# A state-space stage: each group's norm inside the next group, first output tiles row tile by row tile, the norm's factor by transposition

## The chip, the cores and the metric

The kernel runs on one core of one Trainium2 chip. The metric is the device time of one execution in microseconds (us), and below it the span from the first to the last instruction in the profile. Engines: PE is TensorE (matmuls), PEld its weight loads, DVE is VectorE, ACT is ScalarE, POOL is GpSimd, SP is SyncE, which here only issues DMAs. TensorE is granted one of two clocks, 1.2 or 2.4 GHz; the profile gives it as a share of 2.4 GHz.

## The reference, cut to what matters

The program is four blocks of two models on a sequence of 512 positions and a width of 1024: attention, MLP, convolution, MLP, then a state-space mixer, a gated convolutional feed-forward block, latent attention and a second feed-forward block. The change is inside the state-space mixer alone:

```
zxbcdt = x @ in_proj
z, xbc, dt = the three parts;  xbc = silu(causal_conv(xbc));  xs, B, C = its parts
for each of 8 groups g, with 4 heads of 64 channels each:
    y[g] = chunked scan of (xs, dt, A, B, C) + D * xs[g]
    y[g] = y[g] * silu(z[g])
    y[g] = y[g] * rsqrt(mean(y[g] * y[g]) + eps) * norm_g      # over the group's 256 channels
mix = y @ out_proj                                            # 2048 -> 1024
```

## The kernel before

Activations lie transposed: channels on the 128 partitions, 512 positions along the free axis, so a tensor of 1024 channels is eight row tiles of 128x512. Every fp32 operand of a matmul is split into a high and a low part, and `product` issues three matmuls for one product: high by high, high by low, low by high. A weight slab (1024x128, 512 KB) comes by DMA into a ring of slots (`load_slabs` on SP, which waits until the slab that had the slot is multiplied). ScalarE rounds it to the high part (`Split.hi`, L458), POOL subtracts to get the low part (`Split.lo`, L466), and TensorE waits for `lo_done`. In this stage the ring has five slots, and the splits run three slabs ahead (`hi_after`, `lo_after`). Their place in the program order of ScalarE and POOL is written out by hand.

The groups are done in two halves of four, `Ssd` with `half` 0 and 1. After each half a `Dense` multiplies that half's 1024 channels by its part of `out_proj` into `acc`, eight output tiles of one slab (24 matmuls) each. One engine's program for a group is `body(i, group, ahead, norm)`: `group` does group i, `ahead` projects group i+1 (six slabs: B, C, two of x, two of z), `norm` finishes the norm of group i-1. The first half projects the second half's first group too, so its last group has a next one, and the second half's last group has none.

On TensorE a body is: `cb_products`; projection 0 of the next group (`project`); `group_spread` of the group before; and for each head k `decays(k)`, projection k+1, `outputs(k)`; then `turn_x` and projection 5 and `group_sums(i,1)`. `outputs(k)` waits for the three low parts of that head's weights (`w_lo`), which come from a chain: `head_exps` (L1983, ScalarE), `weights` (L2073, VectorE), `w_high` (L1989, ScalarE) and the low parts (L2078, VectorE). In between, the next group's convolution runs: `scaled` (L1940, ScalarE), `taps` (L2086, VectorE), `gate` (ScalarE), `silu` (L2096, VectorE).

The norm of a group: two squares on ScalarE (`y_square`, L2003), sums by matmuls with a column of ones (`group_sums`, L1875), `group_var` (L2134, VectorE), the power -0.5 on POOL (L2209), `group_diag` (L2138, VectorE: the identity times the factor, 128x512), `group_spread` (L1881: ones times that diagonal, which brings the factors to all partitions), `group_norm` (L2147, VectorE, two tiles), `y_high` (L2008, ScalarE), `y_low` (L2154, VectorE). `y_copy`, which fetches a head's output on ScalarE, waits until the `y_low` of the group before is done. `Dense` waits row tile by row tile for `y_low` in its first output tile; a tile's eviction (`acc_done`) frees its PSUM bank.

The programs of a body on ScalarE and VectorE, around the change:

```
# ScalarE, head k: head_exps; [k == 0: y_high(i-1)]; w_high; gate(i+1,k); scaled(i+1,k+1); hi_after; y_copy
# VectorE: select; taps(i+1,0); group_norm(i-1); head k: weights; [k == 0: y_low(i-1)]; silu(i+1,k); taps(i+1,k+1)
```

## Time and profile before

| | us |
|---|---|
| median of 3 runs (lowest to highest) | 2998.5 (2998.38 to 3003.95) |
| the profiled execution's own time | 3004.9 |
| its span | 3003.1 |
| mean granted clock of TensorE | 0.943 |
| TensorE busy | 2775.8 (92%) |
| VectorE, ScalarE, POOL busy | 1456.8, 1108.4, 1031.3 |
| state-space stage, first and last group sums, in the span | 1406.8 and 1846.7 |

Times in the rows are microseconds from the start of the span. In a timeline a row has start, duration, engine, line, operation, out<-in, and how many instructions were merged (x3); in brackets stands how long the engine had been idle and whose work ended that. TensorE's matmuls are pipelined, so the time of one is the distance to the next start, not the duration shown.

### The profile page before, as it was taken

How to read it: one execution, taken by the hardware profiler on the slowest of the kernel's cores; microseconds unless marked ns; L12 is line 12 of the kernel's file. 1: busy time of each engine (PE TensorE's matmuls, PEld its weight loads, DVE VectorE, ACT ScalarE, POOL GpSimd, SP SyncE). 2: the span in 40 equal slices, each digit the busy share in tenths (PEclk: the TensorE clock that was granted, in tenths of full speed). 3: DMA queues.
4: the chain of work that ended last, by engine and by line, in shares of the span. 5: the costliest groups of instructions: out<-in, count | busy, mean ns of one | idle time of the engine just before them, and what ended most of it. 6: DMA issues, size and time to landing. Idle time of an engine off the chain costs nothing.

```text
span 3003.1 us, 31271 instructions
## 1 busy us (share of the span) xinstructions
PE 2775.8 (92%) x12746; PEld 2283.0 (76%) x12746; DVE 1456.8 (49%) x2075; ACT 1108.4 (37%) x1826; POOL 1031.3 (34%) x479
## 2 busy tenths in 40 slices
PE   4998899998999999978999997799998799899997
PEld 4887688887887888857777775588887687788886
DVE  2666351433434415166774764364363565463353
ACT  3444242332223324224652653243242344243332
POOL 2232244342443534422323222144443113244441
PEclk9998899999999999979999997799998799899998
DMA  3121133332332333311212211133322012133321
GB/s 114 49 58 43 56 98 94 96 98 63 105 93 73 95 98 98 93 49 50 64 57 70 64 51 36 33 105 90 107 82 77 23 30 64 43 112 88 108 82 59
DMA packets 430719, 223.05 MB, mean 74 GB/s; under 512 B 10160, under 2 KB 427952, under 8 KB 430576
## 3 DMA queue, kind: packets, MB, share of 16 engines
q1 hardware_dynamic: 430576, 221.05, 25.7%
q8 instruction: 101, 1.65, 0.2%
q14 instruction: 42, 0.34, 0.0%
HBM read 218.93 MB, written 2.10 MB: 74 GB/s over the span
## 4 chain that ended last, share of the span: by engine, by line
PE 82%; DVE 11%; ACT 3%; issue 2%; POOL 1%; SPq 1%; DMA 0%; POOLq 0%; ACTq 0%; DVEq 0%
PE ps L492 25%; PE ps L493 25%; PE ps L494 25%; PE ps L712 3%; DVE xT L2073 2%; DVE tmp L2086 2%; DVE bl L2078 1%; PE ps L723 1%; PE ps L937 1%; PE ps L1875 1%; ACT xT L1983 0%; ACT tmp L1940 0%; PE ps L990 0%; ACT wh L458 0%; SPq L444 0%
## 5 line engine op out<-in xcount | busy, mean ns | idle before, releaser
L466 POOL TENSOR_TENSOR wl<-stg,wh 128x1024 fp32r<-128x1024 f32 (+4 forms) x447 | 1002.4, 2249 | 1644.6 <-ACT wh L458 1644.3
L492 PE MATMUL ps<-hh,wh 128*128 128x512 f32 (+1 forms) x2104 | 841.4, 400 | 49.8 <-POOL wl L466 21.7
L493 PE MATMUL ps<-hl,wh 128*128 128x512 f32 (+1 forms) x2104 | 829.9, 394 | 0.0
L494 PE MATMUL ps<-hh,wl 128*128 128x512 f32 (+1 forms) x2104 | 828.9, 394 | 0.0
L458 ACT ACTIVATE wh<-stg 128x1024 fp32r<-128x1024 f32 (+4 forms) x447 | 434.6, 981 | 376.4 <-DMA stg<-in_ffn_down 107.9
L492 PEld LDWEIGHTS ps<-hh,wh 128*128 128x128 f32 (+1 forms) x2104 | 398.9, 190 | 155.0 <-issue 57.9
L494 PEld LDWEIGHTS ps<-hh,wl 128*128 128x128 f32 (+1 forms) x2104 | 398.3, 189 | 89.1 <-issue 2.2
L492 PE MATMUL ps<-bh,wh 128*128 128x512 f32 x1184 | 465.1, 393 | 0.0
L493 PE MATMUL ps<-bl,wh 128*128 128x512 f32 x1184 | 462.9, 391 | 0.0
L494 PE MATMUL ps<-bh,wl 128*128 128x512 f32 x1184 | 462.6, 391 | 0.0
L493 PEld LDWEIGHTS ps<-hl,wh 128*128 128x128 f32 (+1 forms) x2104 | 398.8, 190 | 83.6 <-issue 2.1
L492 PEld LDWEIGHTS ps<-bh,wh 128*128 128x128 f32 x1184 | 224.1, 189 | 47.8 <-issue 1.0
L493 PEld LDWEIGHTS ps<-bl,wh 128*128 128x128 f32 x1184 | 224.0, 189 | 47.3 <-issue 1.0
L494 PEld LDWEIGHTS ps<-bh,wl 128*128 128x128 f32 x1184 | 223.6, 189 | 46.7
L492 PE MATMUL ps<-bh 128*128 128x512 f32 (+4 forms) x368 | 127.6, 347 | 39.3 <-DVE bl L2078 15.6
L664 DVE TENSOR_TENSOR bl<-tmp,bh 128x512 fp32r<-128x512 f32 x64 | 139.9, 2186 | 48.0 <-ACT bh L652 48.0
L1386 DVE SCALAR_TENSOR_TENSOR tmp<-ps,vec,tmp 128x511 f32<-128x511 f32 x88 | 66.0, 750 | 177.7 <-ACT tmp L1371 177.3
L588 DVE TENSOR_TENSOR acc<-acc,ps 128x512 f32<-128x512 f32 x40 | 27.5, 687 | 224.2 <-PE ps L494 224.2
L712 PEld LDWEIGHTS ps<-con,tmp 128*128 128x128 f32 x552 | 102.0, 281 | 41.7 <-issue 29.2
L1371 ACT ACTIVATE tmp<-ps,vec 128x512 f32<-128x512 f32 x88 | 67.8, 772 | 173.2 <-PE ps L494 172.9
L712 PE MATMUL ps<-con,tmp 128*128 128x1 f32 x552 | 99.5, 311 | 33.2 <-ACT tmp L701 33.2
L493 PE MATMUL ps<-bl,bh 128*128 128x512 f32 (+4 forms) x368 | 124.1, 337 | 0.0
(255 smaller groups left out, 2865.7 us busy)
## 6 DMA issues: line engine op xcount, KB each, us to landing
stg<-in_ffn_up SPq DMA_DIRECT2D x88, 512.0 KB, 3.8
stg<-in_mlp_w_up SPq DMA_DIRECT2D x64, 512.0 KB, 4.1
stg<-in_mlp_w_down SPq DMA_DIRECT2D x64, 512.0 KB, 3.9
stg<-in_ssd_in_proj SPq DMA_DIRECT2D x48, 512.0 KB, 3.9
stg<-in_attn_w_qkv SPq DMA_DIRECT2D x24, 512.0 KB, 3.8
stg<-in_conv_w_in SPq DMA_DIRECT2D x24, 512.0 KB, 3.8
stg<-in_ffn_down SPq DMA_DIRECT2D x32, 384.0 KB, 3.4
stg<-in_ffn_down SPq DMA_DIRECT2D x32, 320.0 KB, 3.1
```

The lines of the kernel that those rows point to most:

```text
L458: act.activation(wh[:, slab.slot, w], stg[:, slab.slot, w], ACT.Copy).then_inc(s.hi_done, 1)
L466: pool.tensor_tensor(wl[:, slab.slot, w], stg[:, slab.slot, w], wh[:, slab.slot, w].bitcast(F32), ALU.subtract).then_inc(s.lo_done, 1)
L492: pe.matmul(po, lh, rh, start=start, stop=False)
L493: pe.matmul(po, lh, rl, start=False, stop=False)
L494: return pe.matmul(po, ll, rh, start=False, stop=stop)
L664: dve.tensor_tensor(tile(bl, 4 * i + t), tmp[:, 2 + t % 2, :], tile(bh, 4 * i + t).bitcast(F32), ALU.subtract).then_inc(s.hid_lo, 1)
L712: end = pe.matmul(ps[:, 7, b:b + 1], src[:, b * P:(b + 1) * P], ones[:, 0:1], start=j == 0 and b == 0, stop=j == self.n - 1, skip_group_ch ...
L723: pe.matmul(ps[:, self.bank, :], ones, diag[:], start=True, stop=True).then_inc(s.bc_done, 1)
L1371: act.activation(tmp[:, 3 * u + n, :], ps[:, 2 * u + n, :], ACT.Identity, bias=v("ffn_b", 2 * i + (self.b0 + n * FFN_T + u)), scale=self.t ...
L1386: dve.scalar_tensor_tensor(y[:, 1:T], x[:, 0:T - 1], self.taps(n, 1, i, u), y[:, 1:T], ALU.mult, ALU.add).then_inc(s.ffn_tap, 1)
L2073: dve.scalar_tensor_tensor(self.decay[:, row, w], self.decay[:, row, w], dt, cb[:, row, w], ALU.mult, ALU.mult).then_inc(s.w_done, 1)
L2086: op = dve.scalar_tensor_tensor(y[:, d:T], x[:, 0:T - d], self.conv_col(i, n, 3 - d), y[:, d:T], ALU.mult, ALU.add)
```

## The change

It moves the steps of a group's norm to other places in the four engines' programs, replaces the way the factor is spread, and starts the first output tiles earlier.

- The factor: `group_diag` goes. `group_spread` transposes each of the factor's four columns, read as a broadcast 128x128 operand, into the four quarters of the bank.
- TensorE: `group_sums(i,1)` moves from the end of body i behind projection 0 of body i+1; `group_spread` moves into projection 1, ahead of its fifth row tile.
- VectorE: `group_var` of the group before comes behind `select`; `group_norm` moves behind the first head's `weights`, just ahead of `y_low`.
- ScalarE: `y_high` moves behind `hi_after` of head 0.
- POOL: the power comes at the start of a body instead of between the splits of its end.
- Output tiles: `Dense.together` multiplies the first four (first half) or three (second half) output tiles row tile by row tile. In the second half its steps are spread over the last group's heads (`fill`), in the first half they stand around the last group's sums and spread. The output tiles' PSUM banks change, and some slabs are split earlier.

```diff
+        def together(self, pe):
+            for n in range(self.early):
+                pe.wait_ge(s.lo_done, self.st.at(n, 0) + 1)
+            for j in range(DT_):
+                self.ready(pe, j)
+                for n in range(self.early):
+                    slab = slabs[self.st.at(n, 0)]
+                    w = slice(j * P, (j + 1) * P)
+                    end = product(pe, ps[:, self.banks[n], :], wh[:, slab.slot, w], wl[:, slab.slot, w],
+                                  self.xh[:, j, :], self.xl[:, j, :], j == 0, j == DT_ - 1)
+                    if j == DT_ - 1:
+                        end.then_inc(s.multiplied, 1)
+                yield j
...
             for i in loop(pe, st.iters):
-                for t in range(self.tiles):
-
-                    pe.wait_ge(s.acc_done, self.tiles * i + (SEED + self.before + t - self.ring + 1))
+                for t in range(self.early, self.tiles):
+
+                    ring = t - self.banks.index(self.banks[t]) or DT_ if self.early else self.ring
+                    pe.wait_ge(s.acc_done, self.tiles * i + (SEED + self.before + t - ring + 1))
...
         def group_spread(self, pe, i):
-            pe.wait_ge(s.y_diag, i + self.g0 + 1)
-            pe.matmul(ps[:, 7, :], ones, diag[:], start=True, stop=True).then_inc(s.y_bc, 1)
+            pe.wait_ge(s.y_rstd, i + self.g0 + 1)
+            for b in range(TB):
+                end = pe.transpose(ps[:, 7, b * P:(b + 1) * P], orstd[:, b:b + 1].to_broadcast([P, P]), ident)
+            end.then_inc(s.y_bc, 1)
...
         def tensor(self, pe):
+            out = self.out.together(pe)
+
+            def fill(steps):
+                for _ in range(steps):
+                    next(out, None)
+
             def body(i, group, ahead, norm=False):
                 if group:
                     self.cb_products(pe, i)
                 if ahead:
                     self.project(pe, i + 1, 0)
                 if norm:
-                    self.group_spread(pe, i - 1)
+                    self.group_sums(pe, i - 1, 1)
                 for k in range(HPG):
                     if group:
                         self.decays(pe, i, k)
+                    spread = norm and k == 0
                     if ahead:
-                        self.project(pe, i + 1, k + 1)
+                        self.project(pe, i + 1, k + 1,
+                                     (lambda j: self.group_spread(pe, i - 1) if j == 4 else None) if spread else None)
+                    elif spread:
+                        fill(1)
+                        self.group_spread(pe, i - 1)
+                        fill(1)
+                    elif group:
+                        fill(2 if k == 1 else 1)
                     if group:
                         if k == 3:
                             self.group_sums(pe, i, 0)
@@ -1912,8 +1951,6 @@
                 if ahead:
                     self.turn_x(pe, i + 1)
                     self.project(pe, i + 1, 5)
-                if group:
-                    self.group_sums(pe, i, 1)
...
             body(3, True, self.i0 == 0, True)
-            self.group_spread(pe, 3)
             if self.i0 == 0:
                 pe.wait_ge(s.x_lo, 2 * (self.g0 + 4) + 2)
+                fill(2)
+            self.group_sums(pe, 3, 1)
+            fill(1 - self.i0)
+            self.group_spread(pe, 3)
+            fill(DT_)
...
@@ -2017,8 +2058,6 @@
                 for k in range(HPG):
                     if group:
                         self.head_exps(act, i, k)
-                        if norm and k == 0:
-                            self.y_high(act, i - 1)
                         self.w_high(act, i, k)
                     if ahead:
                         self.gate(act, i + 1, k)
@@ -2029,10 +2068,14 @@
                         else:
                             self.z_gates(act, i + 1, 0)
                         hi_after(act, self.st, k + 1, i + 1 - self.i0)
+                    if norm and k == 0:
+                        self.y_high(act, i - 1)
                     if group:
                         if k == 3:
                             self.y_square(act, i, 0)
                         self.y_copy(act, i, k)
+                        if i == 3 and k == 1 and not ahead:
+                            split.hi(act, self.out.st.first + self.out.st.ring)
                 if ahead:
                     self.x_high(act, i + 1)
                 if group:
@@ -2040,6 +2083,8 @@
                 if ahead:
                     self.z_gates(act, i + 1, 1)
                     hi_after(act, self.st, 5, i + 1 - self.i0)
+                if i == 3 and ahead:
+                    split.hi(act, self.out.st.first + self.out.early)
...
@@ -2158,14 +2196,15 @@
             def body(i, group, ahead, norm=False):
                 if group:
                     self.select(dve, i)
+                if norm:
+                    self.group_var(dve, i - 1)
                 if ahead:
                     self.taps(dve, i + 1, 0)
-                if norm:
-                    self.group_norm(dve, i - 1)
                 for k in range(HPG):
                     if group:
                         self.weights(dve, i, k)
                         if norm and k == 0:
+                            self.group_norm(dve, i - 1)
                             self.y_low(dve, i - 1)
 
                         if k == 2:
@@ -2182,12 +2221,9 @@
                     self.x_low(dve, i + 1)
                 if group:
                     self.skip_and_gate(dve, i, 1)
-                    self.group_var(dve, i)
                 if ahead:
                     self.keep_x(dve, i + 1)
                     self.z_silus(dve, i + 1, 1)
-                if group:
-                    self.group_diag(dve, i)
...
+            self.group_var(dve, 3)
...
                 lo_after(pool, self.st, 5, 0)
             for i in range(4):
                 ahead = i + 1 - self.i0 < self.st.iters
-                if ahead:
-                    lo_after(pool, self.st, 4, i + 1 - self.i0)
-                pool.wait_ge(s.y_var, i + self.g0 + 1)
-                pool.tensor_tensor(orstd, ovar, half4, ALU.pow).then_inc(s.y_rstd, 1)
+                if i > 0:
+                    self.group_power(pool, i - 1)
                 if ahead:
                     lo_after(pool, self.st, 5, i + 1 - self.i0)
+                else:
+                    split.lo(pool, self.out.st.first + self.out.st.ring)
+            if self.i0 == 0:
+                split.lo(pool, self.out.st.first + self.out.early)
+            self.group_power(pool, 3)
+
+        def group_power(self, pool, i):
+            pool.wait_ge(s.y_var, i + self.g0 + 1)
+            pool.tensor_tensor(orstd, ovar, half4, ALU.pow).then_inc(s.y_rstd, 1)
...
                 kind = ("residual", None, True) if half == 0 else ("add", "sums")
-                d = add(Dense(st_ssd[half][1], bh, bl, 1, ssd.ready, *kind))
+                d = ssd.out = add(Dense(st_ssd[half][1], bh, bl, 1, ssd.ready, *kind))
+                d.begin(*((4, (3, 4, 5, 6, 3, 4, 5, 6)), (3, (0, 1, 2, 3, 4, 5, 6, 0)))[half])
```

## Rows read from the trace of the kernel before

**Rows 1.** The page: engines (busy, share, instructions), one group of instructions, DMA issues.

```profile
PE 2775.8 (92%) x12746; PEld 2283.0 (76%) x12746; DVE 1456.8 (49%) x2075; ACT 1108.4 (37%) x1826; POOL 1031.3 (34%) x479
...
L664 DVE TENSOR_TENSOR bl<-tmp,bh 128x512 fp32r<-128x512 f32 x64 | 139.9, 2186 | 48.0 <-ACT bh L652 48.0
...
stg<-in_ssd_in_proj SPq DMA_DIRECT2D x48, 512.0 KB, 3.9
```

**Rows 2.** Timeline of TensorE in a steady group of the first half.

```profile
1461.60 1.05 PE L1875 MATMUL ps<-con,tmp 128*128 128x1 f32 x8 [2.63 <-ACT tmp L2003]
...
1480.48 1.02 PE L1881 MATMUL ps<-diag,con 128*128 128x512 f32 x2
...
1482.38 0.44 PE L492 MATMUL ps<-hh,wh 128*128 128x512 f32 x1
...
1488.57 0.44 PE L492 MATMUL ps<-bh 128*64 128x512 f32 x1 [0.49 <-DVE bl L2078]
...
1490.37 0.45 PE L1853 MATMUL ps<-bh,cr 128*128 128x512 f32 x1
...
1491.46 0.45 PE L492 MATMUL ps<-hh,wh 128*128 128x512 f32 x1
...
1496.97 0.40 PE L492 MATMUL ps<-bh 128*64 128x512 f32 x1
```

**Rows 3.** Stretches: length, busy PE PEld DVE ACT POOL, granted clock, DMA.

```profile
1462.56:1465.98 3.42, 3.42 (x15) 2.55 (x16) 0.00 (x0) 0.01 (x1) 0.91 (x1) 0.50 0.00 0
...
1801.30:1847.40 46.10, 26.70 (x110) 20.83 (x108) 24.43 (x43) 19.32 (x40) 3.44 (x3) 0.68 0.04 12
```

**Rows 4.** TensorE's waits in the last group: total, times, longest.

```profile
PE ps L492 <- DVE bl L2078: 11.1, 3, 4.4
```

**Rows 5.** Timeline of ScalarE in the steady group, and at the first half's end.

```profile
1485.16 0.63 ACT L2008 ACTIVATE bh<-tmp 128x512 fp32r<-128x512 f32 x1
...
1488.12 0.78 ACT L1940 ACTIVATE tmp<-ps,vec 128x512 f32<-128x512 f32 x1
1488.79 1.05 ACT L458 ACTIVATE wh<-stg 128x1024 fp32r<-128x1024 f32 x1
...
1584.28 1.05 ACT L458 ACTIVATE wh<-stg 128x1024 fp32r<-128x1024 f32 x1
```

**Rows 6.** Timeline of POOL in the steady group.

```profile
1474.52 2.39 POOL L466 TENSOR_TENSOR wl<-stg,wh 128x1024 fp32r<-128x1024 f32 x1
...
1489.92 2.66 POOL L466 TENSOR_TENSOR wl<-stg,wh 128x1024 fp32r<-128x1024 f32 x1 [5.02 <-ACT wh L458]
```

**Rows 7.** Timeline of VectorE in the steady group.

```profile
1474.59 2.88 DVE L2138 TENSOR_TENSOR diag<-con,sm 128x512 f32<-128x512 f32 x1 [0.30 <-POOL sm L2209]
...
1488.43 0.69 DVE L2154 TENSOR_TENSOR bl<-xT,bh 128x512 fp32r<-128x512 f32 x1
...
1489.63 0.69 DVE L2096 SCALAR_TENSOR_TENSOR tmp<-tmp 128x512 f32<-128x512 f32 x1
...
1492.46 1.93 DVE L2073 SCALAR_TENSOR_TENSOR xT<-xT,stg,cb 128x512 f32<-128x512 f32 x4
1494.31 1.62 DVE L2078 TENSOR_TENSOR bl<-xT,bh 128x512 fp32r<-128x512 f32 x3
```

**Rows 8.** The eight transposes of x alone: length, busy PE PEld, granted clock, DMA.

```profile
1465.73:1466.66 0.93, 0.93 (x8) 0.93 (x8) 0.87 0.06 18
```

**Rows 9.** Timeline of TensorE at the end of the first half.

```profile
1583.58 0.95 PE L1875 MATMUL ps<-con,tmp 128*128 128x1 f32 x8
1588.84 2.08 PE L1881 MATMUL ps<-diag,con 128*128 128x512 f32 x2 [4.31 <-DVE diag L2138]
1589.92 1.42 PE L492 MATMUL ps<-bh,wh 128*128 128x512 f32 x1
```

**Rows 10.** Timeline of TensorE at the end of the second half.

```profile
1845.22 1.87 PE L1875 MATMUL ps<-con,tmp 128*128 128x1 f32 x8 [2.92 <-ACT tmp L2003]
...
1850.23 1.42 PE L492 MATMUL ps<-bh,wh 128*128 128x512 f32 x1
```

**Rows 11.** Timeline of VectorE at the end of the second half.

```profile
1852.71 0.69 DVE L2154 TENSOR_TENSOR bl<-xT,bh 128x512 fp32r<-128x512 f32 x1
```

More of the change, by code:

```diff
@@ L277, in program @@
         y_rstd = new("y_rstd")
-        y_diag = new("y_diag")
         y_bc = new("y_bc")
@@ L548, in __init__, with begin, bank_of @@
             self.sq0 = tally("acc_sq", DT_) if gather == "squares" else 0
+        early = 0
+        def begin(self, count, banks):
+            self.early, self.banks = count, banks
+        def bank_of(self, t):
+            return self.banks[t] if self.early else self.bank + t % self.ring
+        def together(self, pe):
[11 more added lines that the diff above has]
+                yield j
         def tensor(self, pe):
@@ L558, in tensor @@
                         pos = t * self.parts + q
-                        multiply(pe, st, pos, i, ps[:, self.bank + t % self.ring, :], self.xh, self.xl, x0, first=q == 0,
+                        multiply(pe, st, pos, i, ps[:, self.bank_of(t), :], self.xh, self.xl, x0, first=q == 0,
                                  last=q == self.parts - 1,
-                                 ready=(lambda j, x0=x0: self.ready(pe, x0 + j)) if t == 0 else None)
+                                 ready=(lambda j, x0=x0: self.ready(pe, x0 + j)) if t == 0 and not self.early else None)
                         x0 += st.slabs[pos][0]
@@ L583, in vector @@
                     j = self.tiles * i + t
-                    m, po = tile(acc, j), ps[:, self.bank + t % self.ring, :]
+                    m, po = tile(acc, j), ps[:, self.bank_of(t), :]
                     if self.kind == "copy":
@@ L1819, in __init__, with project @@
             self.st, self.g0, self.i0, self.steps = st, GROUPS // 2 * half, half, steps
-        def project(self, pe, i, pos):
+        def project(self, pe, i, pos, between=None):
             j = i + self.g0
@@ L1828, in project @@
                 pe.wait_ge(s.sc_conv, 4 * j + (SEED + max(0, pos - 2)))
-            multiply(pe, self.st, pos, i - self.i0, ps[:, pos % 3, :], hh, hl, 0)
+            multiply(pe, self.st, pos, i - self.i0, ps[:, pos % 3, :], hh, hl, 0, ready=between)
         def cb_products(self, pe, i):
@@ L2134, in group_var @@
             dve.tensor_scalar(ovar, ps[:, 7, 0:4], 1.0 / (2 * P), LN_EPS, ALU.mult, ALU.add).then_inc(s.y_var, 1)
-        def group_diag(self, dve, i):
-            dve.wait_ge(s.y_rstd, i + self.g0 + 1)
-            dve.tensor_tensor(diag[:].rearrange("p (b t) -> p b t", b=TB),
-                              ident.rearrange("p (a t) -> p a t", a=1).to_broadcast([P, TB, P]),
-                              orstd.rearrange("p (b a) -> p b a", a=1).to_broadcast([P, TB, P]),
-                              ALU.mult).then_inc(s.y_diag, 1)
         def group_norm(self, dve, i):
```

## The prediction

> **What bounds the kernel now.** I read the page first, then the state-space stretch group by group, then TensorE's timeline through one group, and only then the other engines at the places where TensorE waits. The page says that TensorE is busy for 92% of the span [rows 1]; whatever makes TensorE wait, or shortens its list, moves the end. In a steady group (the second of the first half) its list has no hole but two. It waits 0.49 us before the first head's output products, for VectorE's last low part, and 2.63 us before the first group sums, for ScalarE's square [rows 2]. From the same rows I take the lengths: one projection (24 matmuls) 1496.97 - 1491.46 = 5.51 us, so 0.23 us a matmul; one head's outputs 1490.37 - 1488.57 = 1.80; one head's decays 1491.46 - 1490.37 = 1.09. The reader is also to see what an idle TensorE costs afterwards. Right behind the 2.63 us wait the granted clock is 0.50 for 3.42 us, that is 1.2 GHz [rows 3], so 1.7 us of work is lost on top of the wait. The last group, which has no next group to project, is the other weak place: of 46.1 us only 26.7 are busy, at a mean clock of 0.68 [rows 3], and three waits for low parts make up 11.1 us [rows 4].
>
> The change has four parts: the order inside a steady group, the factor, and the two ends of the halves.
>
> **The steady group.** Five groups have both a group before them to norm and one after them to project: three in the first half, two in the second. On TensorE group_sums moves from the end of a group behind the next one's first projection; that is neutral. The matter is where the norm's own steps now stand. On ScalarE, y_high(i-1) moves from ahead of w_high to behind scaled(i+1,1) and behind the split of a weight slab. On VectorE, y_low(i-1) stays ahead of silu(i+1,0) and taps(i+1,1), and weights of head 1 come after these. So head 1's low parts now hang on the end of projection 1. I add up from that end (1482.38 + 5.51 = 1487.89 in the old trace):
> ScalarE starts scaled 0.23 later, the split 0.67 after that, and the split takes 1.05 [rows 5], in all 1.95. POOL starts its own subtraction for that slab 0.08 behind it and takes 2.39 [rows 6], to 4.42. y_high comes after the split on ScalarE and takes 0.63 [rows 5], so y_low is ready only when POOL is already running. Does VectorE run beside POOL? The diag multiply, which reads two SBUF tiles and runs beside POOL's subtraction, takes 2.88 us [rows 6, 7]. L664, the same subtraction of two SBUF tiles into 128x512 as y_low, has a mean of 2.19 us in the MLPs, where POOL subtracts at the same times [rows 1], against 0.69 for y_low in the old place [rows 7]. So I let y_low wait for POOL's end. Two of them at a spacing of 0.60 bring it to 5.62. From the start of silu to the end of head 1's low parts the old trace has 1494.31 + 1.62 - 1489.63 = 6.30 [rows 7], which gives 11.9.
> TensorE meanwhile has outputs(0), decays(1) and projection 2: 1.80 + 1.09 + 5.51 = 8.40. It then waits 3.5 us for outputs(1), where it now waits for nothing: in the old order the low parts end at 1495.93, 1.04 before they are wanted [rows 2, 7]. I take 3.4, since outputs(0) starts a little late. A wait of this length is followed by the half clock, as the 2.63 us one is; +1.7. Queued behind y_low on VectorE are silu, taps and weights; behind y_copy(0) on ScalarE, which waits for both y_low, are the exponentials of head 1, but they have silu and taps to hide in, 1492.46 - 1489.63 = 2.8 us [rows 7].
>
> On locks the Trainium skill's page "SBUF — State Buffer", section "SBUF: two separate sides", says that a VectorE op with two SBUF inputs and a GpSimd op that reads SBUF take the shared port pair as an exclusive lock, so that the later one fully blocks. By that rule the wait is the 3.4 us above; if the two ran side by side it would be the lower bound worked out next. The rows on diag and L664 agree with the rule.
>
> Bounds of this wait. Without a block, the second y_low ends 0.63 + 0.63 + 0.69 after the split's 1.95, at 3.9, and head 1's low parts at 10.2: a wait of 1.8, and perhaps no half clock. Above: the half clock could last twice as long, +1.7.
>
> Savings in such a group: the 0.49 us wait before outputs(0) mostly goes (0.45), because group_norm no longer stands ahead of weights. The first weights op now meets POOL's earlier subtraction instead, so I don't count the rest of that lead.
>
> **The factor by transposition.** The two diag matmuls occupy TensorE for about 1482.38 - 1480.48 - 1.09 = 0.81 us [rows 2]; diag itself is on VectorE, where it costs the steady group nothing, since VectorE then waits for the next projection. Four transposes replace them. Eight of the turning of x take 0.93 us [rows 8], so four take 0.46: -0.4 in each group. A broadcast stationary operand is not in the trace; bounds 0 and -0.8. The Trainium skill, "TensorE: Matmul & The Clock Gate", section "Part 4: PE-mode transpose", gives about 275 ns for one inside a kernel. By that, as an estimate, four cost 1.1 us, more than the diag matmuls, and the sum would rise by 0.65 in each group; the 0.93 us for eight here is less than half of that, so it is left aside.
> Sum for a steady group: -0.4 - 0.45 + 3.4 + 1.7 = +4.25, of which I take off 0.2, as head 1's delay lets the later wait for the square shrink a little: about +4, and five times +20.
>
> **End of the first half.** Old: the sums at 1583.58, 4.31 us idle for diag, two diag matmuls at the half clock, first output matmul at 1589.92: 6.3 us [rows 9]. New: the early four tiles ask at their first step for the low parts of all four slabs. The third slab's split on ScalarE follows z_gates, which follows the last projection: 1584.28, 1.05 us [rows 5]; the fourth comes behind it. POOL then has two subtractions in a row: 1584.28 + 1.05 + 0.08 + 2 x 2.39 = 1590.2, or 6.6 us of idle TensorE from 1583.58, where the old order needed the low part of one slab that was long there. After it nothing waits: 24 matmuls cover the sums' chain through VectorE and POOL, row tiles 3 to 5 (36 matmuls, 8.2 us) cover norm, high and low. So 6.6 + 0.9 sums + 0.46 = 8.0 instead of 6.3: +1.7. Then a new wait: slab 5 can only be loaded when the first tile ends, and all four end within 2.1 us, so that four loads start almost together. One load alone lands in 3.9 us [rows 1]; with 1.05 for the split and 2.39 for POOL slab 5 is ready 7.4 to 10 us after tile 0's end, while TensorE has 3 x 0.69 + 5.51 = 7.6 us. I take +2 (bounds 0 and 2.5). Together +3.7.
>
> **End of the second half.** Row tiles 0 to 5 of three tiles, 54 matmuls or 12.3 us, move into the last group's waits, which have 11.1 us by [rows 4]. What is left begins later than before: from the sums at 1845.22 to the first y_low's end (1852.71 + 0.69) the old trace has 8.2 us [rows 10, 11]; diag and its matmuls' saving take off 1.0 to 1.3, so 7.0, where the old output began after 5.0 [rows 10]. Net -12.3 + 2.0 = -10.3. Inside the last group I count nothing: fuller heads 0 and 1 gain clock, while the splits of two more slabs stand on ScalarE ahead of head 2's exponentials (2 x 1.05) and their POOL parts (2 x 2.39) meet head 2's weights. Bounds -4 and +5.
>
> **Sum**: +20 + 3.7 - 10.3 = +13.4 us on the profiled execution's 3004.9 us (span 3003.1). Its time lies 6.4 above the median of the three runs, 2998.5, and I put the difference on that: 3012 us.
>
> **Rivals.**
> (a) Forecast, chance 0.55: as above, with 5 x (2.5 to 5.5), first end 1 to 6, second end -14 to -6: about 3002 to 3024.
> (b) VectorE is not held by POOL, or the clock stays up after the wait: per steady group 1.8 - 0.85 = +1, so +5 + 3.7 - 10.3 = -1.6, 2997 us; no change. For it: no row has y_low itself beside POOL. Against it: L664. Chance 0.18.
> (c) The other side: the change does what it says, and head 1's low parts still come in time. It is decided by whether projection 1's end plus 11.9 us can shrink to 8.4 + 0: the slack is 1.04 us today, so y_low would have to be done within about 2 us of projection 1. Then -0.85 in five groups, -4.3 + 3.7 - 10.3 = -11: 2987 us, or 2980 with the last group's better clock. For it: VectorE has idle stretches in every group. Against it: the program order on ScalarE. Chance 0.2.
> (d) Worse: the half clock after outputs(1) lasts into head 2 and the last group's splits cost their upper bound: 5 x 5.7 + 3.7 - 10.3 + 5 = +27, 3026 us. Chance 0.07.
> About 0.2% (6 us) is what a measurement of this kernel can tell from no change. From (a) to (d): slower 0.59, same 0.2, faster 0.21. The range that leaves out most of (d) and the far half of (c) is 2985 to 3022; (a) alone has 3002 to 3024.
>
> **What the profile after would show.** In each of five groups a TensorE wait of 3 to 3.5 us before outputs(1), released by VectorE's low part, followed by a granted clock of 0.50; the first y_low at over 2 us instead of 0.69; four transposes in about 0.46 us; 6.6 us of idle before the first early matmul of the first half, released by POOL; a wait of some 2 us for slab 5; the last output of the second half some 10 us earlier from the last group's start. The prediction is wrong if outputs(1) starts without a wait, or if the early tiles of the first half start at once.

## The result and the profile after

The changed kernel takes 3013.15 us in the median of five runs, the kernel before 2998.5 us beside it: a ratio of 1.0044 [1.0029, 1.0058], slower by 0.44%. On a second chip the same two gave 3012.08 and 3002.86 us, 1.0037 [1.0025, 1.005]. The profiled execution took 3011.4 us (span 3009.6), 6.5 us more than the profiled one of before. That one, at 3004.9 us, lies near the top of what the kernel before takes from execution to execution (2997.8 to 3005.1 us), and the code ahead of the state-space stage, which the change does not touch, took 3.3 us less in the changed kernel's profiled execution. Within the stage the two profiled executions differ by 10.4 us.

The page of the changed kernel first, its engines:

```profile
PE 2772.6 (92%) x12762; PEld 2282.6 (76%) x12762; DVE 1459.9 (49%) x2067; ACT 1106.5 (37%) x1826; POOL 1031.4 (34%) x479
```

Busy times are those of [rows 1] within 4 us. What is new is in the waits. TensorE's largest between 1357 and 1904 us (total, times, longest), for low parts of weights, for squares and for POOL's low parts of slabs:

```profile
PE ps L491 <- DVE bl L2123: 24.9, 9, 6.4
PE ps L1898 <- ACT tmp L2044: 20.5, 9, 3.1
PE ps L491 <- POOL wl L465: 7.1, 2, 6.5
```

The same in the kernel before, between 1357 and 1900 us:

```profile
PE ps L1875 <- ACT tmp L2003: 23.9, 9, 2.9
PE ps L492 <- DVE bl L2078: 15.6, 10, 4.4
PE ps L1881 <- DVE diag L2138: 8.7, 3, 4.3
```

The waits for low parts of weights grew from 15.6 to 24.9 us, those for POOL are new, those for diag are gone.

Where did the time go? Stretches of the kernel before: a steady group, and the last group with the second half's output, each from its first matmul to the end (columns as in [rows 3]).

```profile
1473.02:1527.89 54.87, 51.76 (x264) 42.24 (x264) 40.11 (x64) 33.28 (x60) 15.70 (x7) 0.97 0.21 58
1800.84:1896.50 95.66, 74.51 (x306) 59.38 (x305) 44.52 (x64) 29.30 (x50) 23.95 (x11) 0.80 0.17 50
```

The same two stretches of the changed kernel, and between them four short ones: the clock behind three waits for head 1's low parts or for the square, one of which (1559.30) is not followed by the half clock of [rows 3], and around the end of the wait at the first half's end:

```profile
1472.17:1532.14 59.97, 54.59 (x265) 44.91 (x264) 42.36 (x63) 33.05 (x59) 15.31 (x7) 0.91 0.20 53
...
1441.75:1445.15 3.40, 3.40 (x17) 3.02 (x15) 2.42 (x4) 2.94 (x4) 1.19 (x1) 0.50 0.00 0
...
1520.32:1527.14 6.82, 6.82 (x29) 5.73 (x29) 0.70 (x2) 1.78 (x3) 1.41 (x1) 0.50 0.11 30
...
1559.30:1562.70 3.40, 3.40 (x23) 2.86 (x24) 2.46 (x4) 2.17 (x3) 0.39 (x1) 1.00 0.00 1
...
1595.35:1602.18 6.83, 5.07 (x12) 4.04 (x13) 0.00 (x0) 0.00 (x0) 1.51 (x1) 0.50 0.00 0
...
1819.03:1903.55 84.52, 68.92 (x317) 56.16 (x315) 45.11 (x61) 30.01 (x51) 24.63 (x11) 0.88 0.20 56
```

The last stretch is 11.1 us shorter. The steady group is 5.1 us longer, at a lower mean clock. The four steady groups without output tiles are longer by 3.5, 5.1, 3.6 and 5.2 us, the group with the first half's output by 6.1. The first group of each half is 1.1 and 0.9 us shorter, mostly since its last sums (0.8 us) now stand in the next group; with the last stretch this makes up the 10.4 us.

TensorE in that steady group, with its two waits and the four transposes, then the first half's end and the last group:

```profile
1484.28 0.60 PE L1905 MATMUL ps<-con,sm 128*128 128x128 f32 x4
1484.63 0.48 PE L491 MATMUL ps<-hh,wh 128*128 128x512 f32 x1
...
1499.28 0.44 PE L491 MATMUL ps<-bh 128*64 128x512 f32 x1 [3.23 <-DVE bl L2123]
...
1519.88 1.55 PE L1898 MATMUL ps<-con,tmp 128*128 128x1 f32 x8 [2.15 <-ACT tmp L2044]
...
1597.11 0.77 PE L491 MATMUL ps<-bh,wh 128*128 128x512 f32 x1 [6.55 <-POOL wl L465]
...
1628.92 0.47 PE L491 MATMUL ps<-bh,wh 128*128 128x512 f32 x1 [0.59 <-POOL wl L465]
...
1823.89 0.63 PE L1876 MATMUL ps<-bh,cr 128*128 128x512 f32 x1 [2.02 <-DVE bh L2106]
...
1849.67 0.69 PE L491 MATMUL ps<-bh 128*64 128x512 f32 x1 [6.37 <-DVE bl L2123]
```

The other engines of the changed kernel at these places, VectorE first. In the steady group they are the norm's low parts, silu and head 1's low parts; in the last group select and head 2's weights.

```profile
1489.95 2.46 DVE L2192 TENSOR_TENSOR bl<-xT,bh 128x512 fp32r<-128x512 f32 x1 [1.20 <-ACT bh L2049]
1492.33 0.68 DVE L2192 TENSOR_TENSOR bl<-tmp,bh 128x512 fp32r<-128x512 f32 x1
1492.93 0.68 DVE L2141 SCALAR_TENSOR_TENSOR tmp<-tmp 128x512 f32<-128x512 f32 x1
...
1497.61 1.62 DVE L2123 TENSOR_TENSOR bl<-xT,bh 128x512 fp32r<-128x512 f32 x3
...
1820.86 2.62 DVE L2106 TENSOR_SCALAR bl<-wh,gmask 128x512 fp32r<-128x512 f32 x1
...
1843.35 4.72 DVE L2118 SCALAR_TENSOR_TENSOR xT<-xT,stg,cb 128x512 f32<-128x512 f32 x4 [5.51 <-ACT xT L2024]
```

POOL's subtractions beside them: of the steady group, the first half's end, the last group's start and its head 2.

```profile
1489.47 2.39 POOL L465 TENSOR_TENSOR wl<-stg,wh 128x1024 fp32r<-128x1024 f32 x1 [5.32 <-ACT wh L457]
...
1592.22 4.64 POOL L465 TENSOR_TENSOR wl<-stg,wh 128x1024 fp32r<-128x1024 f32 x2 [10.63 <-ACT wh L457]
...
1820.85 2.35 POOL L465 TENSOR_TENSOR wl<-stg,wh 128x1024 fp32r<-128x1024 f32 x1 [12.23 <-ACT wh L457]
...
1841.88 5.12 POOL L465 TENSOR_TENSOR wl<-stg,wh 128x1024 fp32r<-128x1024 f32 x2 [16.98 <-ACT wh L457]
```

ScalarE in the steady group: the slab's split, and behind it the two high parts of the norm.

```profile
1488.35 1.05 ACT L457 ACTIVATE wh<-stg 128x1024 fp32r<-128x1024 f32 x1
1489.29 0.62 ACT L2049 ACTIVATE bh<-xT 128x512 fp32r<-128x512 f32 x1
```

The reader is to see the chain of the prediction in its order: split 1488.35, y_high 1489.29, POOL already running at 1489.47, y_low from 1489.95 to 1492.41, after POOL's end at 1491.86, and head 1's outputs at 1499.28. The y_low that took 0.69 us in [rows 7] has 2.46. At the end of the first half the two subtractions end at 1596.86 and TensorE starts 0.25 us later, in place of the 4.31 us for diag in [rows 9].

### The profile page after: what moved, and what is told of

Its sections match the earlier page's. It is cut to its first block, busy times and chain, and to the rows that moved or that the text cites. A ratio compares the mean times of both kernels' runs of the same rounds, so it can differ in the third digit from the quotient of the medians.

```text
span 3009.6 us, 31292 instructions
## 1 busy us (share of the span) xinstructions
PE 2772.6 (92%) x12762; PEld 2282.6 (76%) x12762; DVE 1459.9 (49%) x2067; ACT 1106.5 (37%) x1826; POOL 1031.4 (34%) x479
## 4 chain that ended last, share of the span: by engine, by line
PE 85%; DVE 8%; ACT 3%; issue 2%; POOL 1%; SPq 1%; DMA 0%; POOLq 0%; ACTq 0%; DVEq 0%
PE ps L491 26%; PE ps L492 26%; PE ps L493 26%; PE ps L735 3%; DVE xT L2118 1%; DVE tmp L2131 1%; PE ps L746 1%; ACT wh L457 1%; PE ps L960 1%; PE ps L1876 1%; DVE bl L2123 1%; DVE bl L2192 1%; PE ps L1898 1%; PE ps L1013 0%; POOL wl L465 0%
## 5 line engine op out<-in xcount | busy, mean ns | idle before, releaser
L491 PE MATMUL ps<-bh 128*128 128x512 f32 (+4 forms) x368 | 127.2, 346 | 48.6 <-DVE bl L2123 24.9
```

The lines of the kernel that those rows point to most:

```text
L491: pe.matmul(po, lh, rh, start=start, stop=False)
```

## The experiments

Every time stands beside the kernel before on the same chip; three chips were used, on which that took 3002.2, 3002.9 and 3002.5 us. Of these three the changed kernel itself ran on one (the control), so most distances from it below compare two chips. Lengths of groups are those of the profiled executions. Code ahead of the state-space stage is the same in all of them, and yet it ended between 1357.6 and 1363.8 us from run to run: differences of a few us between two spans say less than those of the stage.

**The control.** The changed kernel once more, on a second chip, together with three of the kernels below (transposes alone, the splits in head 3, all of it together).

> The changed kernel as it is, as the control on this chip: ratio 1.003 to 1.006 to the kernel before, with the same five waits of 3.2 us ahead of the second head's outputs.

3012.08 us against 3002.86, 1.0037 [1.0025, 1.005]. The waits for head 1's low parts were there in all five groups.

**The norm back in its old place, with the rest of the change kept.** This is the term of +20 by itself, but for the last group of the second half, where the norm of the group before moves back too.

```diff
 TensorE, at a body's start and end
-  group_sums(i - 1, 1)
+  group_spread(i - 1)              # between the projection and the decays
...
+  if group and i < 3: group_sums(i, 1)
 ScalarE
+  if norm and k == 0: y_high(i - 1)   # ahead of w_high, as before
 VectorE
-  group_var(i - 1)                 # behind select
+  group_norm(i - 1)                # behind the first taps; group_var(i) at the end
 POOL
-  group_power(i - 1); lo_after(5)
+  lo_after(4); group_power(i); lo_after(5)
```

> The changed kernel with the norm's steps of each steady group back where the kernel before has them (sums and variance at the group's end, power between the last two slabs on POOL, norm ahead of head 0, y_high ahead of w_high, spread ahead of the decays), and with the rest of the change: the transposes, and the first output tiles row tile by row tile at both ends. Theory (the prediction's term of +4 per steady group, five times): 18 to 22 us less than the changed kernel, about 2991 to 2995, so faster than the kernel before by 8 to 11. Rival (the ends of the halves cost what the prediction called gains): about the kernel before or slower.

2992.89 us, 0.997 [0.9958, 0.9982]: 20.3 and 19.2 us below the changed kernel on the two chips on which that ran; by the ratios to the kernel before, 22 and 20 us. Stretches of this kernel, a steady group and the last one:

```profile
1474.70:1529.53 54.83, 51.27 (x267) 42.36 (x266) 39.39 (x63) 33.16 (x60) 15.89 (x7) 0.97 0.21 58
1805.26:1888.70 83.44, 67.25 (x310) 54.22 (x309) 43.75 (x62) 29.18 (x50) 24.68 (x11) 0.86 0.20 57
```

The steady group is as long as before the change, and the last group with its output is 12.2 us shorter than before. So the whole loss is the order of the norm, and the two ends of the halves together are a gain of 9.6 us; the transposes alone, below, give 5.5 us of that. The rival falls.

**Why the low parts are late: two runs.** In the first, y_high goes ahead of the split; in the second, POOL lets both y_low go first, with ScalarE's order as in the changed kernel.

```diff
 ScalarE, head k
-  hi_after(k + 1)
   if norm and k == 0: y_high(i - 1)
+  hi_after(k + 1)
```

> The changed kernel with one step moved: on ScalarE y_high of the group before goes ahead of the split of the weight slab in head 0, right behind scaled. My theory (head 1's weights hang on y_high standing behind the split, and on POOL's subtraction that then blocks y_low): in the profile after, y_high could start at 1488.35 instead of 1489.29, so both y_low are done by 1490.4, before POOL's subtraction begins, and silu starts 2.6 us earlier; the wait before outputs of head 1 shrinks from 3.25 to about 0.65 us in five groups, and the half clock behind it goes: 5 x (2.6 + 1.7) = 21 us off 3013, so 2992. Rival, order alone without any block by POOL: y_low 0.9 us earlier, wait 2.3 us, half clock stays or not: 3000 to 3008. Rival, the wait comes from another chain (weights, exponentials): 3013 as before.

```diff
 POOL
   group_power(i - 1)
+  lo_after(0)
+  wait_ge(y_lo, both of group i - 1)
   lo_after(5)
```

> The changed kernel with the program order of ScalarE, VectorE and TensorE kept, but POOL waits until both y_low are done before it subtracts the slab split in head 0. That takes the block away and leaves the order. My theory (block by POOL 1.75 us of the 3.25): the first y_low takes 0.69 instead of 2.4 us, the wait before outputs of head 1 shrinks to about 1.5 us, the granted clock stays at full behind it: 5 x (1.75 + 1.7) = 17 us off 3013, so 2996. If the clock falls all the same: 3004. Rival, VectorE and POOL don't block each other here: 3013, first y_low unchanged.

VectorE with y_high first:

```profile
1492.72 0.69 DVE L2193 TENSOR_TENSOR bl<-xT,bh 128x512 fp32r<-128x512 f32 x1 [0.26 <-ACT bh L2049]
```

VectorE and POOL with POOL behind, one fence for each:

```profile
1493.76 0.69 DVE L2192 TENSOR_TENSOR bl<-xT,bh 128x512 fp32r<-128x512 f32 x1 [1.21 <-ACT bh L2049]
```

```profile
1495.14 2.78 POOL L465 TENSOR_TENSOR wl<-stg,wh 128x1024 fp32r<-128x1024 f32 x1 [7.18 <-DVE bl L2192]
```

In both y_low takes 0.69 us again. With POOL behind, ScalarE's order is unchanged and the wait falls from 3.25 to 1.5 us: 1.75 us of it is POOL's subtraction. With y_high first it falls to 0.54. Both waits are as expected; the times are not. The first took 3001.12 us (1.0002 [0.9993, 1.0011]) where 2992 was expected, the second 3008.17 (1.0025 [1.0015, 1.0035]) where 2996 was. TensorE's wait for the square took back a part. With y_high first, between 1357 and 1890 us:

```profile
PE ps L1898 <- ACT tmp L2044: 24.2, 9, 3.1
PE ps L491 <- DVE bl L2124: 12.2, 13, 6.4
```

The changed kernel has 20.5 and 24.9 us there; with POOL behind it is 24.3 and 16.9. So a part of the time that outputs(1) no longer waits comes back as up to 1 us more ahead of a group's first sums. The half clock behind these is 6.8 us long in all five steady groups of the second run; in the first and in the changed kernel it is 6.8 us in two and 3.4 in three. In the profiled executions the stage is 17.9 us shorter than in the changed kernel with y_high first, though the whole execution is only 9.0 us shorter, since the code around the stage took longer; with POOL behind the stage is 2.6 us shorter. This rival I had not priced: the two waits of a group lie in a row, and the second waits for ScalarE's queue whatever TensorE does before.

**The square's place.** From that followed a run on the kernel before, one line moved.

```diff
 ScalarE, head 3
   head_exps(3)
+  y_square(0)
   w_high(3)
   ...
-  y_square(0)
   y_copy(3)
```

> The kernel before with one edit: the first square of a group ahead of w_high(3) on ScalarE, right behind head 3's exponentials. Theory (the 2.6 us group-sums wait was never the square's input, only its place in ScalarE's queue): the wait and the half clock behind it go in seven groups, 2.6 + 1.7 us each, so 25 to 30 us less than the kernel before, ratio 0.990 to 0.992. Rival (the square waits for VectorE's skip and gate): under 10 us less.

2971.69 us, 0.9902 [0.9888, 0.9915]. TensorE's waits in three groups of this kernel, 1420 to 1616 us, have no line for the square any more, and its steady group is 50.90 us at a full clock:

```profile
PE ps L1881 <- DVE diag L2138: 4.3, 1, 4.3
PE ps L492 <- DVE bl L2078: 2.5, 6, 0.5
```

```profile
1462.47:1513.37 50.90, 50.04 (x264) 41.34 (x264) 40.13 (x64) 33.27 (x60) 15.75 (x7) 1.00 0.23 63
```

The 2.6 us wait of [rows 2] was a place in ScalarE's queue. In the kernel before, VectorE's gate (first line) had the square's input done at 1451.26, and ScalarE came to the square (second line) at 1460.93, behind a head's high parts, a gate, a tanh and a split:

```profile
1450.57 0.69 DVE L2129 SCALAR_TENSOR_TENSOR xT<-xT 128x512 f32<-128x512 f32 x1
```

```profile
1460.93 0.62 ACT L2003 ACTIVATE tmp<-xT 128x512 f32<-128x512 f32 x1
```

The one line is worth 30.8 us, over twice the whole change, in the other direction.

**The factor by transposition alone**, on the kernel before.

```diff
-  wait_ge(y_diag); matmul(ps[:, 7, :], ones, diag)
+  wait_ge(y_rstd)
+  for b in range(TB): transpose(ps[:, 7, b * P:(b + 1) * P], orstd[:, b:b + 1].to_broadcast([P, P]), ident)
```

> The kernel before with the factor by transposition as the only edit: no diag, four transposes in place of two matmuls; order of everything else as before. Theory (the prediction's term): 0.36 us less on TensorE in each of eight groups, 3.1 us less idle at the end of the first half, about 1 us less at the end of the second, at most 0.8 in the last group: 6 to 7.5 us less than the kernel before, ratio 0.9975 to 0.998. Rival (transposes into the half clock, or a chain that is bound elsewhere): within 2 us of the kernel before, ratio over 0.999.

2997.34 us, 0.9984 [0.9975, 0.9993], 5.5 us less than before: a little under the expected size. TensorE in a steady group of this kernel, and its stretches (a steady group, the first half's end, the last group):

```profile
1491.00 0.44 PE L491 MATMUL ps<-bh 128*64 128x512 f32 x1 [0.93 <-DVE bl L2079]
```

```profile
1475.46:1530.28 54.82, 51.23 (x266) 42.35 (x266) 39.39 (x63) 33.15 (x60) 15.90 (x7) 0.97 0.21 58
1530.28:1632.41 102.13, 95.61 (x463) 78.69 (x462) 63.04 (x87) 43.62 (x70) 38.49 (x17) 0.98 0.26 73
1796.63:1889.07 92.44, 71.83 (x310) 58.62 (x309) 42.59 (x62) 29.12 (x50) 24.02 (x11) 0.82 0.18 51
```

The steady group is not shorter at all: what the spread saves comes back as wait ahead of the first outputs, 0.93 us in place of 0.49. The gain is at the two ends, 6.6 and 3.2 us in these executions, where TensorE waited for diag.

**The end of the first half: two runs.** The splits of the third and fourth output slab go ahead of z_gates; then into head 3.

```diff
 ScalarE, group 3 of the first half
   y_square(1)
+  split.hi(third and fourth output slab)
   z_gates(1); hi_after(5)
-  split.hi(third and fourth output slab)
```

> The changed kernel; at the end of the first half ScalarE splits the third and fourth output slab ahead of z_gates, which waits for the last projection, instead of behind it. My theory (all four low parts are asked for at the first early step): the wait of 6.55 us before it goes wholly, and with it 2 to 3.4 us of the half clock: 8.5 to 10 us off 3013, so 3004. Rival, another thing is late there (x_lo, the fourth slab's landing): a wait of over 3 us stays, 3008 or more.

```diff
 ScalarE, group 3 of the first half, head 3
+  split.hi(third and fourth output slab)
   y_copy(3)
   ...
   z_gates(1); hi_after(5)
-  split.hi(third and fourth output slab)
```

> The changed kernel, but in the last group of the first half ScalarE makes the high parts of the third and fourth output slabs in head 3, ahead of y_copy(3), where it is idle for 3.5 us, instead of behind z_gates and the second square. Theory (the 6.55 us wait at the end of the first half is the chain of two splits and two POOL subtractions that starts too late; the run with the splits only ahead of z_gates left 3.65 us of it, since they stood behind the second square there): the wait goes below 1 us and the 6.8 us of half clock there with it, so 8.5 to 10 us less than the changed kernel, about 3003. Rival (the wait is for the two slabs' loads): it stays at 3.6 us or more, about 3007 to 3010.

The first left 3.65 of the 6.55 us: the square ahead of the splits had to wait for VectorE's gate, with ScalarE idle for 2.14 us, so that the splits began only at 1591.67. It took 3010.94 us (1.0033 [1.0021, 1.0046]), 2.2 less than the changed kernel, where 9 were expected. The second has no wait there at all and takes 3004.28 us (1.0008 [0.9999, 1.0016]), 7.8 less than the control on its chip. The rival, late loads, falls.

**No output splits in head 2 of the last group.**

```diff
 ScalarE and POOL, last group
-  if i == 3 and k == 1 and not ahead: split.hi(ring slabs)
-  else: split.lo(ring slabs)
```

> The changed kernel without the two slab splits inside the last group's second head (ScalarE) and their subtractions on POOL; they come behind the last y_high instead. My theory (2.0 us on ScalarE ahead of the exponentials and 2.7 us of blocked weights make head 2's wait): the wait of 6.37 us shrinks to 1.5 to 2, head 3 begins 4.5 us earlier, with 0 to 1.7 us of clock on top; the fourth tile's slab is ready before the early tiles end. 4.5 to 6 us off 3013: 3008. Rival, the slab is then late for the fourth tile: the gain is given back there by a wait of up to 5 us, 3012.

3006.64 us, 1.0017 [1.0008, 1.0026]. Head 2's wait falls from 6.37 to 1.70 us, and the last group with its output from 84.52 to 80.96; no later output waits for a slab. The two splits were not needed there.

**All of it together, in the changed order and in the old one.** The first is the changed kernel with y_high first, the square early, the splits in head 3, and none in head 2; the second is the kernel with the norm in its old place and the last three of these.

> The changed kernel with four moves on ScalarE and POOL: y_high ahead of the slab's split in head 0, the first square ahead of the last head's y_copy (right behind its exponentials) instead of behind it, the third and fourth output slab's splits in head 3 of the first half's last group, and no extra slab splits in head 2 of the last group. Theory (each stall is one instruction's place in a queue, and the stalls add): the outputs(1) wait goes from 3.25 to 0.5, the group-sums wait of 2.2 to 3.1 and the half clock that follows either go too, so that each of seven steady groups takes 52 to 54 us instead of 54.8 to 60; the first half's end gives back 8.5, the last group 3.5. In all 30 to 45 us less than the changed kernel: 2968 to 2983. Rival (the group sums wait for VectorE's skip and gate behind the earlier square, or another wait takes the place): 2990 to 3000.

> The old order of the norm with the transposes, the output tiles at both ends, and the three moves of the combined kernel that still apply: the early square, the output splits in head 3 of the first half's last group, no extra slab split in head 2 of the last group. Theory (the norm inside the next group has no gain of its own, even without its stalls): 4 to 9 us less than the combined kernel with the changed order (2953.5), since its two waits of 0.5 and 0.8 us per group go: 2944 to 2950. Rival (the changed order is worth something once nothing waits in it): 2956 to 2965.

In the changed order 2953.49 us (0.984 [0.9827, 0.9854]), 58.6 less than the control where 30 to 45 were expected: I had added up the waits and left too little for the clock behind them, since no steady group has a half clock any more. In the old order 2947.61 (0.982 [0.9807, 0.9834]), the fastest here. They ran on two chips and their intervals overlap, so the times alone do not tell them apart; the profiles lie in the same order. A steady group and the last one, first of the changed order:

```profile
1463.95:1515.50 51.55, 49.95 (x265) 41.19 (x264) 40.68 (x63) 32.77 (x59) 15.64 (x7) 1.00 0.23 62
...
1767.52:1848.20 80.68, 69.42 (x317) 56.94 (x315) 40.43 (x61) 29.66 (x51) 24.17 (x11) 0.85 0.21 59
```

and of the old order:

```profile
1462.81:1513.70 50.89, 49.59 (x266) 41.34 (x266) 39.39 (x63) 33.16 (x60) 15.94 (x7) 1.00 0.23 63
1763.82:1839.76 75.94, 64.49 (x310) 52.31 (x309) 42.15 (x62) 28.96 (x50) 24.28 (x11) 0.93 0.22 63
```

Both run steady groups at a full clock. The norm inside the next group has no gain even with its stalls cut to 0.5 and 0.8 us: a steady group is 0.66 us longer than in the old order, whose waits are 0.9 and 0.4 us.

**Select ahead of POOL's subtraction in the last group**, on the fastest kernel.

```diff
 POOL, group 2 of the second half
+  wait_ge(g_sel, 3 * GROUPS)
   lo_after(5)
```

> The kernel above with one more wait: POOL's subtraction at the start of the last group stands behind VectorE's select. Theory (select is blocked for 2.6 us by that subtraction, which costs TensorE 2.0 us of idle and a half clock of 6.8 us behind it): select's second op takes 0.5 us, 1.5 to 5 us less than the kernel above. Rival (the subtraction then blocks the weights of head 0): no difference beyond 1 us.

2948.88 us, 0.9821 [0.9808, 0.9835]: no difference from 2947.61. VectorE's select, and TensorE behind it:

```profile
1767.34 0.48 DVE L2100 TENSOR_SCALAR bl<-wh,gmask 128x512 fp32r<-128x512 f32 x1
```

```profile
1770.80 0.47 PE L491 MATMUL ps<-bh,wh 128*128 128x512 f32 x1 [1.03 <-POOL wl L465]
```

The block is gone (that select took 2.57 us in the kernel above), and so is the 2.0 us wait; the low part that POOL now makes later is waited for in its place, 1.03 us. My rival had the right outcome by another way: not the weights of head 0, the output tile waits. And the half clock that I had counted behind select was not there in the kernel above to be saved.

## Why the prediction was right, point by point

**The steady group (+4, five times).** Right, and by its mechanism. From projection 1's end (scaled starts at 1487.67, 0.23 us after it, so 1487.44) the prediction's 11.9 us give 1499.34; head 1's outputs start at 1499.28. The wait of 3.4 us came as 3.23 to 3.27 in the five groups. y_low took over 2 us because of POOL: with POOL behind it the same op took 0.69. The Trainium skill, "SBUF — State Buffer", section "SBUF: two separate sides", says that of a VectorE op with two SBUF inputs and a GpSimd op that reads SBUF the one that starts first keeps the shared ports and the other fully blocks. The trace agrees for y_low, which starts 0.48 us behind POOL, ends 0.55 us after it and takes 2.46 us against 0.69. With the norm back in its place the kernel is 19.2 to 20.3 us faster; the term was +20.

The parts add up in the two groups that are 3.5 and 3.6 us longer: 3.2 of wait, 1.7 of half clock, less the 0.49 us that outputs(0) no longer waits, less 0.5 at the square (2.15 in place of 2.63), less 0.4 of the spread. That −0.4 is real in this order: from cb_products to projection 1's end the group takes 15.27 us against 14.87, with 0.81 us of sums moved in. (In the old order it comes back as wait, as the transposes alone show.) The four groups sum to 17.4 us, where 16 was forecast.

The clock was right only in sum. The half clock of 1.7 us was charged behind each of these waits. In the profiled execution four of the five have it; the one at 1559.26, with 3.26 us of idle before it, is followed by a clock of 1.00. Where it is missing, TensorE reaches the group sums sooner and waits 3.1 us there instead of 2.15. In the groups that are 5.1 and 5.2 us longer, it is the half clock behind the square's wait that lasts twice as long, 6.8 us in place of 3.4; the prediction had that 1.7 us as its upper bound, but behind outputs(1).

**The end of the first half (+3.7).** The 6.6 us of idle came as 6.55, released by POOL. The wait for slab 5 came as 0.59 instead of 2: the term was mis-sized, within its bounds of 0 and 2.5. With the norm in its old place this stretch (group 3 with the output tiles) is 109.94 us against 108.76 before, +1.2. That is a balance of two parts that the prediction did not take apart: the transposes alone give 6.6 here, and the early tiles, with their 6.55 us of wait for POOL, take 7.8 back (102.13 us against 109.94). The splits in head 3 win that back: 105.83 us against the control's 114.14.

**The end of the second half (−10.3).** Measured −12.2 with the norm in its old place, −11.1 in the changed kernel, where the sums of the group before have moved in. The size was right, the mechanism only half: that it came out so near is in part luck. The prediction moved 12.3 us of matmuls into 11.1 us of waits and counted the clock at nothing, within bounds of −4 and +5. By the two stretches shown, idle time fell from 21.15 to 15.60 us only; the other 5.6 us came off the busy time, as the mean clock rose from 0.80 to 0.88. The heads' waits for low parts fell from 11.1 to 6.4 us. And the output left over began 5.7 us after the start of the last sums, not 7.0. Inside the last group there are two waits that I did not price: 2.02 us for select, which POOL's subtraction blocks and which no step of mine named, and 6.37 for head 2's low parts, of which 4.67 is the added splits (without them it is 1.70, and the stretch 3.6 us shorter). The wait for select is not new as a length: transposes alone show 1.98 us there, in the place where the kernel before waited for diag.

**The sum.** +20 + 3.7 − 10.3 = +13.4; measured +14.65 on the first chip and +9.2 on the second, and 10.4 within the stage by the profiles. The ends together came out at −9.6 by the times (2992.89 against 3002.51) instead of −6.6. The forecast of 3012 lies 1 us from 3013.15; with 5 us between the two chips, that closeness is luck; that the kernel is slower stands on both. The bounds of (a) were added up too narrowly: 5 x (2.5 to 5.5), 1 to 6 and −14 to −6 give about 2998 to 3026, not 3002 to 3024; the measured time lies in both.

**The rivals.** (b), no block by POOL, is excluded by the two runs on y_low, and its price for that case was too low as well: with the block gone the kernel still takes 3008, since the wait for the square grows. (c) is what y_high first brings about, low parts that are nearly in time; it gives 3001 and not 2987, in part for the same reason.

What stays open: why of waits that are alike one is followed by the half clock and the next isn't, and why the old order's combined kernel is 4.7 us shorter in its last group than the changed order's, where both have the wait for select and only one, the changed order, has a half clock behind it.

## What to carry to other kernels

Before an edit that gives a bounding engine less to do, look at what that engine waits for next: here shorter spreads in the old order only lengthened the next wait, earlier outputs lost part of their gain to it, and most of the time came when the last wait of the row, the square's place in ScalarE's queue, was moved. A stall of which the input is long there is a matter of program order on another engine; read the releasing engine's timeline just before the release, and try the move alone. When work is moved between queues, write down for each engine what then stands directly ahead of it, and whether POOL is then in the middle of a subtraction beside a VectorE op that reads SBUF.

## What was not expected of the hardware

VectorE's select has one tensor input and one column, and still it took 2.62 us beside POOL's subtraction and 0.48 without it; the prediction had counted only ops with two tensor inputs. The weights, with two tensor inputs and a column, show it too: four took 4.72 us beside POOL's two subtractions in head 2, and 1.94 in the same head of the run without these.

A short wait cost well over its length, through the clock behind it. In the run with the early square 2.6 us of wait a group went, and the group became 4.0 us shorter; its mean clock rose from 0.97 to 1.00. Four transposes of a broadcast column take 0.35 us from start to start of the next matmul, 0.09 each at a clock of 1.00; the eight of [rows 8] take 0.93, 0.12 each at a mean clock of 0.87.
